# The second block's query rotation on VectorE instead of GpSimd

### What does this kernel compute?

```python
q = (rmsnorm(q_lat, q_norm_w) @ w_q_up).reshape(b, s, MLA_HEADS, MLA_NOPE + MLA_ROPE)
q_nope, q_rope = jnp.split(q, [MLA_NOPE], axis=-1)
kv = (rmsnorm(kv_lat, kv_norm_w) @ w_kv_up).reshape(b, s, MLA_HEADS, MLA_NOPE + MLA_V)
k_nope, v = jnp.split(kv, [MLA_NOPE], axis=-1)
cos, sin = rope_cos_sin(positions, MLA_ROPE)
q_rope = apply_rope(q_rope, cos[:, :, None, :], sin[:, :, None, :])   # t1*cos - t2*sin, t1*sin + t2*cos
k_rope = apply_rope(k_rope, cos, sin)
```

### Which lines change?

GpSimd's six operations go. VectorE computes the same six with its helper `rope`, after the evacuation of the first key and value piece and ahead of the second one's. `rope2_done` is signalled by VectorE's last operation, and GpSimd still waits for it before it issues the mask rows' transfers.

```diff
@@ GpSimd
-            pool.wait_ge(q2_act, 3)
-            pool.wait_ge(q2_dve, 3)
-            pool.wait_ge(scaled, SCALE_FIRST.index("out_ssd") + 1)
-            n1, n2 = ROT1 // 2, ROT2 // 2
-            both = lambda i: trig[:, i, :, n1:NFREQ].unsqueeze(2).broadcast_to([P, TT, MH, n2])
-            h1, h2 = q_tok[:, :, :, NOPE:NOPE + n2], q_tok[:, :, :, NOPE + n2:QK]
-            t4 = [v[:, :, :, :] for v in rope_tmp]
-            TTp = nc.gpsimd.tensor_tensor
-            for v, x_, i in ((t4[0], h1, 1), (t4[1], h2, 0), (t4[2], h2, 1), (t4[3], h1, 0)):
-                last = TTp(v, x_, both(i), ALU.mult)
-            link(last)
-            TTp(h1, t4[0], t4[1], ALU.subtract)
-            TTp(h2, t4[2], t4[3], ALU.add).then_inc(rope2_done, 1)
@@ VectorE
             scaled_input("out_ssd")
+            def turn_queries():
+                dve.wait_ge(q2_act, 3)
+                dve.wait_ge(q2_dve, 3)
+                heads = lambda i: trig[:, i, :, n1:NFREQ].unsqueeze(2).broadcast_to([P, TT, MH, n2])
+                h1, h2 = q_tok[:, :, :, NOPE:NOPE + n2], q_tok[:, :, :, NOPE + n2:QK]
+                rope((h1, h2), (h1, h2), n2, heads(0), heads(1), [v[:, :, :, :] for v in rope_tmp]).then_inc(rope2_done, 1)
             for s in range(4):
                 if s % 2 == 0:
                     split(U0["kvup"] + s // 2 + 2)
...
                     dve.wait_ge(unit_used, U0["kvup"] + s // 2 + 1)
+                if s == 1:
+                    turn_queries()
                 kv = ps[:, (2 * s + 7) % 8, :].rearrange("p (h n) -> p h n", h=4)
```

### What does the profiler show before the change?

The page is one execution under the profiler, slowest core; times in us unless marked ns, Lnnn a source line. Parts: engine busy times, 40 slices in busy tenths (PEclk is TensorE's granted clock), DMA queues, the critical chain, the costliest instruction groups (busy, mean ns, idle before and its releaser), DMA issues.

```text
span 1049.7 us, 13392 instructions
## 1 busy us (share of the span) xinstructions
PE 990.9 (94%) x5001; PEld 830.4 (79%) x5001; DVE 617.8 (59%) x761; ACT 514.1 (49%) x734; POOL 74.6 (7%) x100
## 2 busy tenths in 40 slices
PE   6999999899999999999988898989998899999996
PEld 5888888688788888877876677978997678888884
DVE  4555445764755455456776584655653556666765
ACT  5544443565564443445554265425442356465653
POOL 2300000000100000000005251100000000000000
PEclk9999999999999999999999898999999999999999
DMA  8865655441455655554344051224552424646441
GB/s 283 263 195 190 197 178 185 160 180 41 161 186 195 192 180 187 200 200 159 113 168 140 3 186 56 81 92 149 201 199 82 130 101 162 209 159 201 168 152 41
DMA packets 106777, 166.01 MB, mean 158 GB/s; under 512 B 5676, under 2 KB 79692, under 8 KB 106604
## 3 DMA queue, kind: packets, MB, share of 16 engines
q1 hardware_dynamic: 104640, 160.39, 45.8%
q0 software_dynamic: 1936, 5.00, 1.6%
q10 hardware_dynamic: 160, 0.07, 0.0%
HBM read 164.38 MB, written 1.05 MB: 158 GB/s over the span
## 4 chain that ended last, share of the span: by engine, by line
PE 84%; DVE 8%; ACT 5%; issue 1%; DMA 1%; POOL 0%; POOLq 0%; ACTq 0%; SPq 0%; DVEq 0%
PE ps L1700 24%; PE ps L1702 24%; PE ps L1701 24%; DVE w_lo L1143 2%; DVE arena L1587 2%; PE ps L1998 2%; PE ps L1966 1%; ACT w_hi L576 1%; PE ps L1893 1%; PE ps L1900 1%; ACT xT_hi L631 1%; PE ps L2241 1%; PE ps L1724 1%; PE ps L1970 1%; PE ps L2227 1%
## 5 line engine op out<-in xcount | busy, mean ns | idle before, releaser
L1143 DVE TENSOR_TENSOR w_lo<-raw,w_hi 128x2048 fp32r<-128x2048 f32 (+2 forms) x143 | 327.9, 2303 | 176.9 <-ACT w_hi L576 176.7
L1700 PE MATMUL ps<-w_hi,xT_hi 128*128 128x512 f32 (+2 forms) x898 | 348.9, 389 | 13.9 <-DVE w_lo L1149 3.2
L1702 PE MATMUL ps<-w_hi,xT_lo 128*128 128x512 f32 (+2 forms) x898 | 341.9, 381 | 0.0
L1701 PE MATMUL ps<-w_lo,xT_hi 128*128 128x512 f32 (+2 forms) x898 | 341.4, 380 | 0.0
L576 ACT ACTIVATE w_hi<-raw 128x2048 fp32r<-128x2048 f32 (+2 forms) x143 | 269.8, 1898 | 96.0 <-PE ps L1702 81.9
L1700 PEld LDWEIGHTS ps<-w_hi,xT_hi 128*128 128x128 f32 x898 | 170.6, 190 | 47.6 <-issue 9.2
L1702 PEld LDWEIGHTS ps<-w_hi,xT_lo 128*128 128x128 f32 x898 | 170.3, 190 | 32.6
L1701 PEld LDWEIGHTS ps<-w_lo,xT_hi 128*128 128x128 f32 x898 | 170.6, 190 | 29.9
L1700 PE MATMUL ps<-w_hi,hT_hi 128*128 128x512 f32 x232 | 90.9, 392 | 1.8 <-DVE hT_lo L1277 1.8
L1702 PE MATMUL ps<-w_hi,hT_lo 128*128 128x512 f32 x232 | 90.5, 390 | 0.0
L1701 PE MATMUL ps<-w_lo,hT_hi 128*128 128x512 f32 x232 | 90.3, 389 | 0.0
(11 more groups left out here) (273 smaller groups left out, 1033.6 us busy)
## 6 DMA issues: line engine op xcount, KB each, us to landing
raw<-in_ffn_w_gu SPq DMA_DIRECT2D x88, 512.0 KB, 4.8
raw<-in_ffn_w_down SPq DMA_DIRECT2D x44, 512.0 KB, 3.9
raw<-in_w_ffn_up SPq DMA_DIRECT2D x44, 512.0 KB, 5.4
raw<-in_w_in SPq DMA_DIRECT2D x38, 512.0 KB, 4.6
raw<-in_w_out SPq DMA_DIRECT2D x24, 512.0 KB, 4.2
raw<-in_w_ffn_down SPq DMA_DIRECT2D x22, 512.0 KB, 4.2
raw<-in_w_mem_k SPq DMA_DIRECT2D x8, 512.0 KB, 4.4
raw<-in_w_mem_v SPq DMA_DIRECT2D x8, 512.0 KB, 4.6
```

The costliest lines, as they stand in the source:

```text
L1143: TTn(w_lo[HOME[k]][:, 0:n], raw[k % RING][:, 0:n], w_hi[HOME[k]][:, 0:n].bitcast(F32), ALU.subtract).then_inc(resid, 1)
L1700: pe.matmul(out_, lh, rh, start=first, stop=False, **kw)
L1701: pe.matmul(out_, lh, rl, start=False, stop=False, **kw)
L1702: return pe.matmul(out_, ll, rh, start=False, stop=last, **kw)
```

### What were the times without the change?

| | before |
|---|---|
| time, median of 3 (lowest to highest) | 1050.96 us (1050.93 to 1051.23) |
| profiled execution: its own time | 1051.46 us |
| profiled execution: span | 1049.7 us |
| busy TensorE / its weight load | 990.9 us (94%) / 830.4 us (79%) |
| busy VectorE / ScalarE / GpSimd | 617.8 us (59%) / 514.1 us (49%) / 74.6 us (7%) |
| chain that ended last, by engine | TensorE 84%, VectorE 8%, ScalarE 5%, issue 1%, DMA 1% |

### Faster or slower?

Run time stayed within half a per cent, up by 0.31%.

| | before | after |
|---|---|---|
| time, median of 9 runs each | 1050.93 us (1050.39 to 1051.47) | 1054.25 us (eight runs from 1053.33 to 1055.31) |
| ratio | | 1.0031, 95% interval 1.002 to 1.0042 |
| profiled execution: own time, span | 1051.46 us, 1049.7 us | 1055.31 us, 1053.5 us |

The change made the kernel slower by 0.31%. The ninth run of the changed kernel took 1535.02 us at a mean granted clock of 0.613 and is left out of the ratio; the median of the other eight is 1054.06 us. The profiled execution of the changed kernel is the slowest of these eight.

What follows compares the result with a forecast made beforehand. The prediction took VectorE's queue ahead of the third key and value evacuation to bound this stage. Adding 3.8 us and returning 0.8 gave 3.0 us net: 1050.96 + 3.0, or 1053.9 us, range 1052.5 to 1055.2.

Steps and rivals of the forecast that it cites:

- VectorE sets the end of this stage: Around the key and value evacuations: VectorE runs without a gap while TensorE idles 2.37 us, waiting for the third evacuation.
- Six operations cost 3.8 us: In VectorE's queue before the third evacuation: six 128x512 operations add 3.4 to 4.1 us, say 3.8.
- 0.8 us come back: At VectorE's second split: without GpSimd's products beside it, it returns from 3.08 to 2.28 us, saving 0.8 us.
- GpSimd's chain was off the path: Ahead of the last 48 transposes: TensorE waited for VectorE's xT_lo, so removing GpSimd's rotation chain gains nothing.
- the mask rows' transfers start earlier to no use: On GpSimd after the rotation: the mask rows' transfer starts earlier, but nothing waits for it; no gain counted.
- The low clock after the pause is already there: At the transposes after TensorE's pause: the clock is already low before the change, 16 taking 2.78 us, 48 later 5.44.
- The delay reaches the end: Behind this stage: TensorE, ScalarE and VectorE hand work on and weights load ahead, so the 3.0 us delay reaches the end.
- The strongest way to "not slower": Behind this stage, such as at attention's VectorE maxima: a wait absorbs most delay, ending near 1051.5 us; within 0.2% given 0.14.
- the prediction's sum: Net delay at TensorE's restart: 3.8 us of added operations less 0.8 us from the second split, 3.0 us later.

### Why was the prediction right?

The main cause of the measured 3.3 us: the rotation stands in VectorE's queue ahead of the key and value evacuation that TensorE waits for, and it moved TensorE's next work by 2.92 us. The longer pause then let TensorE's first transposes run at the lower clock, 0.86 us more.

Some words for what follows: a split is VectorE's computing of the remainder of a weight unit; an evacuation is the copying of one of the four key and value pieces out of PSUM; xT_lo is the remainder of the transposed state-space output, which VectorE computes after TensorE's first transposes. Points of the stage are counted from the start of its first split.

- *VectorE sets the end of this stage, though the profile calls TensorE's pause "issue".* Right. TensorE went on 7.74 us after the first split's start before the change and 10.67 after it. With the rotation moved behind the evacuations and nothing else changed it was 6.93; with the rotation's four products done twice, 13.20. In all six kernels profiled it went on 0.13 to 0.15 us after VectorE's third evacuation.
- *Six operations cost 3.8 us.* 3.73 us: five steps of 0.60 to 0.61 us or, at the one wait between dependent operations, 0.72, and the last one's 0.60 until the next instruction.
- *0.8 us come back, because GpSimd no longer stretches the second split.* Right: 3.08 us before, 2.28 after, and 2.27 in a kernel without any rotation, where VectorE had no other reason to be faster. The prediction did not ask why the first split, which also ran beside GpSimd's products, was not stretched: it had begun 0.25 us before the first product, and that product gave way, with 3.19 us instead of 1.28. Net 2.91, against 3.0 predicted.
- *GpSimd's chain was off the path, and the mask rows' transfers start earlier to no use.* The runs agree. With no rotation at all, TensorE's wait ahead of the last 48 transposes still ended with xT_lo. The transfers went out 5.04 us earlier (626.77 against 631.81); the program has TensorE wait for them before the attention, but this wait ended with a ScalarE evacuation both before and after, 0.83 us each time.
- *The low clock after the pause is already there.* This step failed: the prediction gave the clock no cost. Before, the ten transposes that ScalarE waits for began at the full clock and took 1.52 us; after the longer pause they ran at half from the first and took 2.38, 0.86 us more. Filling the pause with other matrix work kept the clock full, and xT_lo began 1.07 us sooner. The Trainium skill, "TensorE: Matmul & The Clock Gate", section "Part 1: The HAM clock gate", says that a monitor of recent activity sets one of two clocks; the trace agrees, with 1.00 and 0.50 granted in this stage.
- *The delay reaches the end.* Right in the profiled execution: 3.78 us at the start of xT_lo, 3.8 at the end of the span. 2.9 of it are VectorE's queue and 0.9 the clock. The strongest way to "not slower", a later wait that takes up the delay, did not occur there.

In the profiled execution the delay was 3.8 us where the prediction's sum has 3.0, and the missing term is the clock. The median, 3.3 us, lies between the 2.9 of the queue and the 3.8 of this execution, the slowest of the eight. That the median came within 0.4 us of the forecast although this term was left out is luck, as far as the runs show. Where the other seven runs were up to 2.0 us faster was not recorded. Later falls of the clock made the profiled executions of three other kernels 3.4 us longer behind this stage. The changed kernel's profiled execution has none of them and still lost 3.8 us, so they are not needed for the loss; how they are spread over the other runs stays open.

### What carries over to other kernels?

Before moving work from an idle engine to a busy one, look at what the receiving engine's next results release, not at its share of busy time: VectorE was 59% busy, but it worked without a gap exactly where TensorE waited for it. A wait called "issue" is worth holding against the ends of the instructions that the program waits for. And where a change lengthens or moves a pause of TensorE, compare the stage in the traces as well as the totals, since the clock can add to the change or hide it somewhere else: here the part of the kernel behind the stage differed by 3.4 us between executions, mostly through the clock, as much as the change itself cost.

### What did the runs show of the hardware?

In this stage, after a pause of TensorE of 2.37 us the granted clock fell to half about 0.9 us after the work had begun again; in pauses of 5.23 and 7.84 us it fell before the pause was over; after one of 3.92 us it fell 1.2 us after the restart; and through pauses of 1.02, 1.54, 1.57 and 1.79 us it stayed full. The length of the pause does not decide alone: one later pause of 1.61 us was followed by a fall in three of the profiled executions, 0.9 to 1.3 us after the restart, and by none in the other three.

Not expected was how far this carries. From the attention's first product to the end of the span the executions took either 410.3 to 410.5 us or 413.7 to 413.9, where TensorE worked at half clock for 6.8 us in all or for twice that. By an estimate from sixteen transposes, 3.65 us at half clock and 1.94 at full, this makes 3.2 of the 3.4 us. Times of one kernel can fall apart as widely: the one without rotation had runs at 1048.6 to 1049.0 us and at 1052.9 to 1053.6. The 35 runs of the kernel before lay between 1049.97 and 1052.71 us.

A VectorE operation of 128x2048 with two SBUF inputs took 2.28 us when it had begun before a GpSimd product and 3.08 when it began while one was running; the products took 1.28 to 1.29 us when they did not begin during such an operation and 3.19 to 3.32 when they did.
